# An item list with third buffers in the input projection, and sums of squares moved off TensorE

### Which function is being tuned?

```python
for l in range(DEPTH):                       # DEPTH = 1
    x = x + hybrid_mixer(rms_norm(x, g_mix[l]), rel_bias, w_in[l], ...)
    x = x + memory_cross_attention(rms_norm(x, g_xattn[l]), rms_norm(mem, g_mem[l]), ...)
    x = x + conv_ffn(rms_norm(x, g_ffn[l]), w_up[l], w_ffn_conv[l], b_ffn_conv[l], w_down[l])
return rms_norm(x, g_final)

def rms_norm(x, g):
    return x * rsqrt(mean(x * x, axis=-1) + EPS) * g
```

### Which lines change?

In the projection the order of work becomes one list of items, PROG, that every engine walks. x and the normed context block get a third buffer, and the key weights and the x of the second and third block are issued without waiting for the loads ahead of them. VectorE adds the eight chunks of squares in two steps to two, and the sum takes two matmuls (13 norms). The scaling signals after each chunk, and the value groups wait chunk by chunk. The memory block's norm and matmuls come one block later, and the bias tables load later. In cross-attention GpSimd adds the squares of seven norms (three before the queries, four before the feed-forward part) to two chunks; the sums of the latter four move from behind the fourth output group to behind the eighth. In the final norm VectorE adds squares four by four, so that a block takes two sum matmuls (five in the last).

```diff
-    xs = [sb(f"xs{i}", 153088 + 12416 * i, 8 * MAXN) for i in range(2)]
-    hN = [sb(f"hN{i}", 177920 + 6144 * i, 8 * 384, BF16) for i in range(2)]
+    xs = [sb(f"xs{i}", (153088, 165504, 134656)[i], 8 * MAXN) for i in range(3)]
+    hN = [sb(f"hN{i}", (177920, 184064, 116032)[i], 8 * 384, BF16) for i in range(3)]
...
-    NL = list(range(NC + 1)) + ["m"] + list(range(NC + 1, NB))
+    NL = list(range(NC + 2)) + ["m"] + list(range(NC + 2, NB))
     norm_no = {k: a + 1 for a, k in enumerate(NL)}
 
     def xin(k):
 
         a = norm_no[k] - 1
         n = 256 if k == "m" else BL[k][3]
-        return xs[a % 2][:, 0:8 * n], d_x[a % 2], 16 * (a // 2 + 1)
+        return xs[a % 3][:, 0:8 * n], d_x[a % 3], 16 * (a // 3 + 1)
...
+    def norm_of(k):
+
+        a = norm_no[k]
+        out = [(None, "st", k), (None, "ln", k)]
+        if a < len(NL):
+            out += [(None, "sq", NL[a])]
+        out += [(None, "h", k)]
+        if a < len(NL):
+            out += [(None, "sm", NL[a])]
+        return out
+
+    PROG = [(None, "sq", 0), (None, "sm", 0)] + norm_of(0)
+    for j in range(NB):
+        vs, ks, qs = (of_block(j, w_) for w_ in "VKQ")
+        i = j - NC
+        if j == 0:
+            PROG += vs + norm_of(1)
+        elif j == 1:
+            PROG += vs + of_block(0, "K") + ks[0:2] + norm_of(2) + ks[2:]
+        elif j < NC:
+            PROG += vs[0:len(vs) - 1] + norm_of(j + 1) + vs[len(vs) - 1:] + ks
+        elif i == 0:
+            PROG += vs[0:2] + norm_of(j + 1) + vs[2:] + ks + qs
+        elif i == 1:
+            PROG += vs[0:2] + norm_of("m") + vs[2:] + ks[0:2] + norm_of(j + 1) + ks[2:] + qs
+        else:
+            ms = [(j, "M", 2 * (i - 2) + k) for k in range(2)]
+            if j == NB - 1:
+                PROG += vs + ms[0:1] + ks + ms[1:2] + qs
+            else:
+                PROG += vs + ms[0:1] + norm_of(j + 1) + ks + ms[1:2] + qs
...
-                if oc == 3 and j >= 2:
+                if oc == 7 and j >= 2:
...
+    zs_made = [(j, k) for j in range(NFB) for k in range(8) if k % 4 == 3 or (j == NFB - 1 and k > 4)]
+    zs_made += [(NFB - 1, 4)]
+    zs_made = sorted(zs_made)
+    zs_no = {jk: m + 1 for m, jk in enumerate(zs_made)}
+    za_made = [(j, k) for j in range(NFB) for k in (1, 2, 3, 5, 6, 7) if (j, k) < (NFB - 1, 4)]
+    za_no = {jk: m + 1 for m, jk in enumerate(za_made)}
...
-            pe.wait_ge(s_sq1, norm_no[k])
+            pe.wait_ge(s_sm1, 2 * norm_no[k])
             b = bank_no["st", k]
-            sums(b, normed3(k), 8, n, s_st1)
+            sums(b, normed3(k), 2, n, s_st1)
...
+                for kc in range(8):
+                    pe.wait_ge(s_h1, 8 * (norm_no[j] - 1) + kc + 1)
+                    m = t.matmul(bank(b, 512), lhsT=h3[:, kc, c0:c0 + 128], rhs=w_in3[G_V][:, kc, :], start=kc == 0, stop=kc == 7)
+                m.then_inc(s_pg1, 1)
...
         def xstat(j):
-            pe.wait_ge(s_xsq, j + 1)
             b = bank_no["xst", j]
-            sums(b, sq2, 8, EB[j][1], s_xst)
+            if j < 2:
+                pe.wait_ge(s_xsq, j + 1)
+                sums(b, sq2, 8, EB[j][1], s_xst)
+            else:
+                pe.wait_ge(s_xq, 2 * (j - 1))
+                sums(b, sq2, 2, EB[j][1], s_xst)
...
         def fstat(j):
             n = fblk[j][1] + 2
-            pe.wait_ge(s_fsq, j + 1)
             b = bank_no["fst", j]
-            sums(b, sqf3, 8, n, s_fst)
+            if j == NFB - 1:
+                pe.wait_ge(s_fsq, j + 1)
+                sums(b, sqf3, 8, n, s_fst)
+            else:
+                pe.wait_ge(s_fq, 2 * j + 2)
+                sums(b, sqf3, 2, n, s_fst)
...
         def zstat(j, k):
+            if (j, k) not in zs_no:
+                return
             n = fblk[j][1]
             b = bank_no["zst", j]
-            if k == 0:
+            if k == 3:
                 take(b)
-            pe.wait_ge(s_zsq, 8 * j + k + 1)
-            t.matmul(bank(b, n), lhsT=ones, rhs=sqz[DOWN_ORDER[k]][:, 0:n], start=k == 0, stop=k == 7).then_inc(s_zst, 1)
+            if (j, k) in za_no:
+                pe.wait_ge(s_zq, za_no[j, k])
+            else:
+                pe.wait_ge(s_zsq, 8 * j + k + 1)
+            src = sqz[DOWN_ORDER[k - 3 if (j, k) in za_no else k]]
+            t.matmul(bank(b, n), lhsT=ones, rhs=src[:, 0:n], start=k == 3, stop=k == 7).then_inc(s_zst, 1)
...
         def sq_of(k):
-            act.wait_ge(s_st1, norm_no[k] - 1)
-            if k != "m" and 2 <= k < NC:
-                act.wait_ge(s_pg1, max(pg_no[key] for key in pg_no if key[0] == k - 2))
+            if k != "m" and 3 <= k < NC:
+                act.wait_ge(s_pg1, last_pg(k - 3))
...
+            gain, x3, h3 = C_GMEM if k == "m" else C_GMIX, v3(x, 8), normed3(k)
+            for c in range(8):
+                v.scalar_tensor_tensor(out=h3[:, c, :], in0=x3[:, c, :], scalar=vcol(gain + c), in1=rstd1[:, 0:n],
+                                       op0=ALU.mult, op1=ALU.mult).then_inc(s_h1, 1)
...
+        def sqsum(k):
+            m, n3 = norm_no[k], normed3(k)
+            dve.wait_ge(s_sq1, m)
+            v.tensor_tensor(out=n3[:, 0:4, :], in0=n3[:, 0:4, :], in1=n3[:, 4:8, :], op=ALU.add).then_inc(s_sm1, 1)
+            dve.wait_ge(s_sm1, 2 * m - 1)
+            v.tensor_tensor(out=n3[:, 0:2, :], in0=n3[:, 0:2, :], in1=n3[:, 2:4, :], op=ALU.add).then_inc(s_sm1, 1)
...
+        def zsum(j, oc):
+
+            k, n = DOWN_ORDER.index(oc), fblk[j][1]
+            if (j, k) not in za_no:
+                return
+            dve.wait_ge(s_zsq, 8 * j + k + 1)
+            if k % 4 > 1:
+                dve.wait_ge(s_zq, za_no[j, k - 1])
+            o = sqz[DOWN_ORDER[4 * (k // 4)]][:, 0:n]
+            v.tensor_tensor(out=o, in0=o, in1=sqz[oc][:, 0:n], op=ALU.add).then_inc(s_zq, 1)
...
+            if m > NFB:
+                zsum(*down_items[m - 1])
...
         load_w(G_V)
-        pool.wait_ge(d_win[G_V], 16)
         load_w(G_K)
...
+                if k == 3:
+                    pool.wait_ge(s_h1, 8 * (norm_no[k] - 1))
+                    load_w(G_Q)
+                if k == NC + 1:
+                    pool.wait_ge(s_h1, 8 * norm_no[k])
+                    load_m(0)
+                    load_m(1)
+                if k == NC + 3:
+                    pool.wait_ge(s_h1, 8 * norm_no[k])
+                    pool.wait_ge(s_pg1, last_pg(NC - 1))
+                    for hp in range(3):
+                        g.dma_start(out=tab[hp], in_=tbh[:, 1536 * hp:1536 * hp + 1536]).then_inc(d_tab, 16)
+                    g.dma_start(out=xtab, in_=xtb).then_inc(d_xtab, 16)
...
+        def folded_sums(sq3, n, done, at):
+
+            g.tensor_tensor(out=sq3[:, 0:4, 0:n], in0=sq3[:, 0:4, 0:n], in1=sq3[:, 4:8, 0:n], op=ALU.add).then_inc(done, 1)
+            pool.wait_ge(done, at + 1)
+            g.tensor_tensor(out=sq3[:, 0:2, 0:n], in0=sq3[:, 0:2, 0:n], in1=sq3[:, 2:4, 0:n], op=ALU.add).then_inc(done, 1)
+
         pool.wait_ge(s_og, 8 * NEB)
         pool.wait_ge(s_mx, 2 * NEB)
-        for q in range(NSLOT):
-            load_pair(q)
+        for j in range(NEB + 1):
+            if 2 <= j + 1 < NEB:
+                pool.wait_ge(s_xsq, j + 2)
+                folded_sums(sq2, EB[j + 1][1], s_xq, 2 * (j - 1))
+            if j == 1:
+                for q in range(NSLOT):
+                    load_pair(q)
+            if j >= 2:
+                pool.wait_ge(s_fsq, j - 1)
+                folded_sums(sqf3, fblk[j - 2][1] + 2, s_fq, 2 * (j - 2))
...
-            if norm_no[k] > 2:
-                sp.wait_ge(s_h1, norm_no[k] - 2)
+            if norm_no[k] > 3:
+                sp.wait_ge(s_h1, 8 * (norm_no[k] - 3))
...
         load_x(0)
         sy.dma_start(out=vecs, in_=vecs_d[:, :]).then_inc(d_vecs, 16)
-        sp.wait_ge(d_x[0], 16)
         load_x(1)
         load_x(2)
```

More of the change, by code:

```diff
@@ L176, in vcol @@
         return vecs[:, c:c + 1]
-    d_vecs, d_x = sem("d_vecs"), [sem(f"d_x{i}") for i in range(2)]
+    d_vecs, d_x = sem("d_vecs"), [sem(f"d_x{i}") for i in range(3)]
     d_win = [sem(f"d_win{g}") for g in range(3)]
@@ L195, in build_program @@
     s_sq1, s_st1, s_ln1, s_rs1 = sem("sq1_act"), sem("stat1_pe"), sem("ln1_act"), sem("rstd1_act")
-    s_h1 = sem("h1_dve")
+    s_sm1, s_h1 = sem("sqsum1_dve"), sem("h1_dve")
     s_pg1, s_ea1, s_ed1 = sem("proj_pe"), sem("projevac_act"), sem("projevac_dve")
@@ L218, in build_program @@
     s_dg, s_dadd = sem("down_pe"), sem("dadd_dve")
+    s_xq, s_fq = sem("xsqsum_pool"), sem("fsqsum_pool")
+    s_zq = sem("zsqsum_dve")
     s_zsq, s_zst, s_zln, s_zrs, s_z = sem("zsq_act"), sem("zstat_pe"), sem("zln_act"), sem("zrstd_act"), sem("z_dve")
@@ L242, in normed3 @@
             return hown3[:, :, BL[k][2] - H0:BL[k][2] - H0 + n]
-        return v3(hN[k % 2][:, 0:8 * n], 8)
+        return v3(hN[k % 3][:, 0:8 * n], 8)
     def tiles_of(j):
@@ L248, in tiles_of @@
         return list(range(first // 128, (t0 + n) // 128))
[L252 to L282, removed]
+    def of_block(j, what):
```

(91 more changed lines are left out.)

### Where does the old version spend its time?

The page is one execution under the profiler, slowest core; times in us unless marked ns, Lnnn a source line. Parts: engine busy times, 40 slices in busy tenths (PEclk is TensorE's granted clock), DMA queues, the critical chain, the costliest instruction groups (busy, mean ns, idle before and its releaser), DMA issues.

```text
span 1102.9 us, 20799 instructions; the slowest of 8 cores (1094.9 to 1102.9 us)
## 1 busy us (share of the span) xinstructions
PE 1033.4 (94%) x7548; PEld 597.1 (54%) x7560; DVE 642.1 (58%) x1119; ACT 563.8 (51%) x844; POOL 181.9 (16%) x182
## 2 busy tenths in 40 slices
PE   3898999999998769999999999999999999999996
PEld 1454567565655535655555555555555555555553
DVE  1453312378677646674565798888888887113234
ACT  3344554657676635547464476666666665012111
POOL 0000000011213020000000044444444435000000
PEclk9899999999999969999999999999999999999998
DMA  9585865623121849002000012222222224701213
GB/s 212 138 179 178 193 157 101 145 72 108 31 88 21 134 138 233 13 15 44 1 1 1 1 26 52 39 38 36 35 37 36 37 37 76 135 1 62 62 62 122
DMA packets 53604, 85.40 MB, mean 77 GB/s; under 512 B 28032, under 2 KB 41472, under 8 KB 51456
## 3 DMA queue, kind: packets, MB, share of 16 engines
q0 software_dynamic: 10320, 35.68, 19.6%
q1 hardware_dynamic: 43184, 48.39, 14.5%
HBM read 107.14 MB, written 12.58 MB: 109 GB/s over the span
## 4 chain that ended last, share of the span: by engine, by line
PE 82%; DVE 5%; DMA 5%; ACT 3%; issue 3%; DVEq 0%; ACTq 0%; POOL 0%; POOLq 0%; SPq 0%
PE psall L507 58%; PE psall L879 14%; PE psall L711 5%; PE psall L631 4%; DMA w_in<-w_in 3%; DVE t L1240 2%; DMA xs<-xb 1%; PE psall L605 1%; DMA wdn<-w_down 1%; DVE p L1304 1%; ACT rec L975 1%; PE psall L868 1%; ACT rec L977 1%; DVE hN L1202 0%; DVE xres L1437 0%
## 5 line engine op out<-in xcount | busy, mean ns | idle before, releaser
L507 PE MATMUL psall<-hf,wup 128*128 128x412 bf16 (+1 forms) x1760 | 308.3, 336 | 0.1
L507 PEld LDWEIGHTS psall<-hf,wup 128*128 128x128 bf16 x1760 | 170.4, 97 | 137.7 <-issue 0.4
L1530 POOL TENSOR_TENSOR act<-tg,tv 128x410 bf16<-128x410 f32 (+1 forms) x110 | 116.3, 1057 | 313.1 <-ACT tg L1154 312.9
L879 PE MATMUL psall<-act,wdn 128*128 128x410 bf16 (+1 forms) x880 | 158.9, 336 | 1.0 <-DMA wdn<-w_down 1.0
L879 PEld LDWEIGHTS psall<-act,wdn 128*128 128x128 bf16 x880 | 85.7, 97 | 69.0 <-issue 1.4
L1166 ACT ACTIVATE tv<-psall,vecs 128x410 f32<-128x410 f32 (+1 forms) x110 | 76.1, 692 | 64.2 <-PE psall L507 64.2
L1423 DVE SCALAR_TENSOR_TENSOR tv<-psall,vecs,tv 128x410 f32<-128x410 f32 (+1 forms) x110 | 70.6, 642 | 47.3 <-ACT tv L1166 47.3
L1166 ACT ACTIVATE tg<-psall,vecs 128x410 f32<-128x410 f32 (+1 forms) x110 | 76.0, 691 | 38.2 <-PE psall L507 38.1
L507 PE MATMUL psall<-hown,wb 128*128 128x410 bf16 (+1 forms) x480 | 91.7, 337 | 2.2 <-DVE convT L1248 1.2
L1444 DVE TENSOR_TENSOR xres<-psall,xres 128x410 f32<-128x410 f32 (+1 forms) x40 | 23.3, 583 | 118.4 <-PE psall L879 118.4
L1179 ACT ACTIVATE sqz<-xres 128x410 bf16<-128x410 f32 (+1 forms) x40 | 21.3, 543 | 132.6 <-DVE xres L1444 132.6
(11 more groups left out here) (134 smaller groups left out, 1393.2 us busy)
## 6 DMA issues: line engine op xcount, KB each, us to landing
wup<-w_up POOLq DMA_DIRECT2D x22, 512.0 KB, 5.1
xs<-xb SPq DMA_DIRECT2D x7, 1536.0 KB, 8.7
yT<-xres SPq DMA_DIRECT2D x16, 410.0 KB, 3.0
wdn<-w_down POOLq DMA_DIRECT2D x8, 704.0 KB, 13.9
xres<-xT SPq DMA_DIRECT2D x3, 1640.0 KB, 19.0
xs<-xb SPq DMA_DIRECT2D x4, 1024.0 KB, 7.4
vscr<-vst SPq DMA_DIRECT2D x32, 128.0 KB, 4.9
V<-vscr SPq DMA_DIRECT2D x8, 512.0 KB, 6.8
```

The costliest lines, as they stand in the source:

```text
L507: m = t.matmul(out, lhsT=lhsT, rhs=rhs, start=i == 0, stop=i == len(pairs) - 1)
L879: x = t.matmul(bank(b, n), lhsT=wdn3[oc][:, q, :], rhs=act_of(j, q)[:, 0:n], start=q == 0, stop=q == NPAIR - 1)
L1530: g.tensor_tensor(out=act_of(j, q)[:, 0:n], in0=tg[i % 3][:, 0:n], in1=tv[i % 3][:, 0:n], op=ALU.mult).then_inc(s_ab, 1)
```

### What were the times without the change?

| what | value |
|---|---|
| time of the profiled execution | 1104.42 us |
| its span on the slowest core | 1102.9 us (cores: 1094.9 to 1102.9) |
| TensorE (PE) busy | 1033.4 us, 94% |
| VectorE (DVE) busy | 642.1 us, 58% |
| ScalarE (ACT) busy | 563.8 us, 51% |
| GpSimd (POOL) busy | 181.9 us, 16% |
| GpSimd's product of 128x410 (L1530) | 1057 ns, 110 times |

### What was predicted before the run?

The prediction took TensorE to set the time where the change acts. From 1104.5 us it subtracted 11.5 (projection sums), 7.6 (cross-attention), 4.9 (final norm) and 9 (loading), giving about 1072 us, range 1063 to 1083 us.

### What happened to the run time?

Change in run time: -1.4%.

The changed kernel takes 1089.04 us, the median of four runs (1088.22 to 1090.36), against 1104.41 us before: a ratio of 0.9859 with a 95% interval of 0.9842 to 0.9877. It is faster by 15.4 us, clear of noise and about half of the 32 us that were forecast. The profiled execution took 1088.22 us; its span on the slowest core is 1086.7 us.

The account below looks back on a forecast made before the run.

Parts of the forecast that it names:

- the 42 matmuls of cross-attention: Cross-attention: its seven norms drop 42 matmuls from TensorE's queue, where it hardly waits, counted in full at 7.6 us.
- The forecast's sentence on the slower side: Slower at 1108 us if GpSimd needed twice 6.3 us beside VectorE, crowded loads delayed keys and attention waited; chance 0.03.
- the later place of the feed-forward sums: Cross-attention: feed-forward sums move behind the eighth output group, about 7 us later, so GpSimd's adds fit narrowly; no cost counted.
- The sums of the projection: Input projection: 13 norms drop 78 matmuls of about 335 columns instead of 410, counted in full at 11.5 us.
- The loading: Input projection: earlier loads, second-block value groups ahead of the keys and the third buffer together gain 9 us.
- The idle time of 5.2 us between 67.7 and 99.6 us: Input projection: TensorE's later idle time, of which the third buffer should recover half.
- The second block's value groups: Input projection: these groups, some 5 us, now fit ahead of the keys.
- the step that issuing the loads together brings weights forward: Start of the input projection: loads issued together bring the keys forward by perhaps 1 or 2 us.
- The final norm: Last stage: the final norm drops 27 sum matmuls from TensorE's queue, counted in full at 4.9 us.

### Why was the prediction wrong on the size and right on the direction?

The kernel became faster, 1089.04 us against 1104.41 us, because the input projection became 11.7 us shorter and the final norm's stage 4.0 us, by the mean of the cores: matmuls left TensorE in both, and in the projection the new order and the third buffers closed gaps. The forecast was 1072 us with a range of 1063 to 1083 us, and the time lies outside it. The main cause of the miss is cross-attention, where a forecast gain of 7.6 us became a loss of 2.4 us: GpSimd's adds stop VectorE's scalings, and TensorE then waits for VectorE, 6.0 us in all. That the direction came out right owes nothing to this step; the other two gains outweigh it.

**The step that failed: the 42 matmuls of cross-attention count in full, since GpSimd's adds fit narrowly into the time before TensorE needs them.** The forecast asked, for the four feed-forward norms, whether GpSimd would be done in time. It was: its two adds took 5.2 us where 6.3 us had been estimated, and TensorE waited for none of them. What was missing is that they run beside VectorE's eight scalings for the next queries, which then take 9.08 us instead of 4.54 us. VectorE's additions behind them come late, TensorE twice waits 2.9 us for a PSUM bank on every core, and on half of the cores works at a lower clock after such a wait. With the seven norms back on TensorE the stage took 141.9 us, exactly its time before, against 144.3 us in the changed kernel. With the norms on TensorE and the same adds written where nobody reads them it took 148.3 us, so the adds alone cost 6.4 us without any wait for their results. With the adds held back until the scalings were done it took 141.3 us. With only the three query norms on GpSimd, whose adds mostly do not hold up the scalings, it took 138.8 us on six of eight cores, which is the 18 removed matmuls in full. The forecast's sentence on the slower side did name GpSimd beside VectorE as the danger, but priced it as GpSimd being slow, not as VectorE being stopped.

A second cost of this step stood in the forecast at nothing: the later place of the feed-forward sums, behind the eighth output group instead of the fourth. Ahead of the last norm's sums TensorE waits 2.5 to 2.6 us for ScalarE's squares in every kernel with the later place, also with the adds held back, and 0.6 us in every kernel with the earlier one, also with GpSimd's adds beside it. So the later place costs 2.0 us of waiting. An estimate from these rows, 141.9 - 7.6 + 6.0 + 2.0 = 142.3 us, comes near the four cores with 143.1 or 143.2 us; the other four, up to 146.2 us, are those on which the clock fell.

**The sums of the projection were forecast at 11.5 us and are worth 6.5 us.** With eight matmuls for each of the 13 norms again, and all else of the change kept, the projection took 199.1 us against 192.6 us. Two parts of the 11.5 us were not to be had. The first norm's matmuls stood in time in which TensorE waited for weights anyway; the forecast had counted all 13 norms alike, so a thirteenth, 0.9 us, falls away. And one norm, the one behind the memory block's, lies so close to its use that VectorE's adds are now what TensorE waits for: 2.65 us, and on five of eight cores the 48 matmuls behind the wait took 9.64 us instead of 7.96 us, 3.7 us in the mean of the cores. By this estimate the two make up 4.6 of the 5.0 us; no run takes either away by itself.

**The loading was forecast at 9 us and gave 5.2 us, and not in the way forecast.** The idle time of 5.2 us between 67.7 and 99.6 us went away entirely, where half had been counted, so the third buffers and the new order did their part. The second block's value groups do run ahead of the keys, as forecast. What failed is the step that issuing the loads together brings weights forward to where TensorE wants them. The DMA engines were 91% busy in the first 32.3 us before, and 93% after. The key weights landed at about 31 instead of 32.1 us, as forecast, but TensorE came to them at 37.65 us only. The value weights, which it does wait for, landed at 20.8 instead of 17.2 us, and the second block's value groups started at 30.28 us, 3.3 us later than with the loads put back in turn, because that block's x and its norm came later. With the loads in turn the projection was some 2 us shorter, so the order and the buffers alone gave some 7 us (an estimate: 5.2 and 2 us added). The Trainium skill's page "Trainium Kernel Development and Optimization", section "Key Constraints", says that DMAs issued from different queues run on the same 16 engines and interleave, so that issuing them concurrently saves only issue time; the traces here agree as far as they go: x is issued from SyncE's queue and the weights from GpSimd's, and together they made the value weights 3.6 us later.

**The final norm nearly held.** 27 matmuls fewer were forecast at 4.9 us. The stage fell from 171.0 to 167.0 us, by 4.0 us. VectorE adds the squares there too, at 0.36 us each, but between 945 and 1066 us GpSimd does nothing, and VectorE waits 105.5 us of the stage for TensorE.

**The mechanism of the main cause.** The longest of the query scalings shows what stops VectorE, in the traces of core 5 (line, operation, count, shortest, median and longest duration in ns, first and last start in us). In the changed kernel:

```profile
L1243 DVE SCALAR_TENSOR_TENSOR hq<-xres,vecs,rsx x30: 632/639/3704, 479.7 to 566.2; 128x410 bf16<-128x410 f32 x22, 128x408 bf16<-128x408 f32 x8
```

With the seven norms on TensorE:

```profile
L1235 DVE SCALAR_TENSOR_TENSOR hq<-xres,vecs,rsx x27: 634/637/646, 479.8 to 559.4; 128x410 bf16<-128x410 f32 x19, 128x408 bf16<-128x408 f32 x8
```

One scaling lasts 3704 ns beside a GpSimd add of 3300 ns, where 646 ns is the longest without one: the scaling is not slowed in proportion, it stands still for nearly the whole add. Over the eight scalings the delay is 4.54 us beside adds of 5.2 us. Both tensor inputs of a scaling, xres and the factor rsx, lie in SBUF, where all tiles of this kernel but psall lie. VectorE's additions with one input in PSUM do not stand still. In the changed kernel, on core 5:

```profile
508.74 4.84 POOL L1587 TENSOR_TENSOR sq<-sq 128x1640 bf16<-128x1640 bf16 x1 [6.88 <-ACT sq L1104]
...
510.34 3.54 DVE L1420 TENSOR_TENSOR xres<-psall,xres 128x412 f32<-128x412 f32 x7
```

Seven took 3.54 us beside that add, 0.51 us each, and five took 2.54 us, as much each, where no add ran. The Trainium skill's page "SBUF — State Buffer", section "Who interferes with whom", states that a VectorE instruction with two SBUF inputs contends with a GpSimd instruction that reads SBUF; the trace agrees, with 3704 against 646 ns. The same page's section "SBUF: two separate sides" says that of two such instructions whichever starts first gets the shared ports for its whole instruction. The run with three norms on GpSimd shows both outcomes at the same place: a GpSimd add of 4.84 us beside undisturbed scalings of 4.54 us on one core, and an add of 3.35 us beside scalings of 7.57 us on another.

### What carries over to other kernels?

Before work moves to GpSimd, list what VectorE does at that moment. If its instructions read two operands from SBUF, charge VectorE with GpSimd's time (here 4.54 of 5.2 us), and follow what waits for VectorE; a test with the moved work written where nobody reads it separates that charge from the wait for its results. A sum taken off TensorE is worth its full time only where TensorE would not have waited anyway and the engine that takes it over is early enough; moving it later to make room has a price of its own, here 2.0 us. Loads that together already fill the DMA engines (93% busy here) did better issued in the order of their use.

### What did the runs show of the hardware that was not expected?

A short wait can cost more than itself. Around a wait of TensorE of 2.86 us in the changed kernel's cross-attention the granted clock was, on the slowest core, at the lower of its two levels, 1.2 GHz instead of 2.4 GHz, until 2.7 us behind the wait. In the stretch from 539.00 to 543.20 us (length, busy time and instructions of TensorE, its weight loads, VectorE, ScalarE and GpSimd, then the mean granted clock, the share of the DMA engines and GB/s):

```profile
539.00:543.20 4.20, 3.50 (x13) 1.69 (x14) 4.02 (x9) 0.18 (x1) 0.00 (x0) 0.59 0.00 0
```

The mean granted clock was 0.59 there, and the first eight matmuls behind the wait took 2.87 us, where eight take 1.56 us at the full clock. But the same wait had no such price everywhere: on four cores the eight matmuls took 1.55 or 1.56 us behind it, and on four 2.20 to 2.88 us. The former are the four cores on which the stage took 143.1 or 143.2 us, the latter those with 144.8 to 146.2 us. The wait of 2.65 us in the projection was followed by the lower clock on five cores of eight. Why one core and not another is not shown.

Also unexpected: a collision between GpSimd and VectorE can fall either way on cores that run the same instructions, so that one stage took 138.8 us on six cores and 143.4 us on another; and the unchanged attention stage took from 192.0 to 198.7 us, a spread as large as the effects under test. Reading the stage, not the whole time, is what made the experiments decide.
